# Up-projection panels of 256 gate columns, then 256 value columns, in a two-layer decoder step

**Profiler page.** The page is one execution under the profiler, slowest core; times in us unless marked ns, Lnnn a source line. Parts: engine busy times, 40 slices in busy tenths (PEclk is TensorE's granted clock), DMA queues, the critical chain, the costliest instruction groups (busy, mean ns, idle before and its releaser), DMA issues.

```text
span 1768.1 us, 25282 instructions
## 1 busy us (share of the span) xinstructions
PE 1589.8 (90%) x9377; PEld 1227.4 (69%) x9377; DVE 756.9 (43%) x1056; ACT 621.2 (35%) x1057; POOL 543.9 (31%) x464
## 2 busy tenths in 40 slices
PE   6679989986697998999999978999888999999997
PEld 4456656663475765767666656665578999999996
DVE  2460031124376867667776786006433221221221
ACT  2411233223224441444234343236433442342341
POOL 1211222210042332333333334330013444444443
PEclk9887998877798999999999989998999999999999
DMA  8564898643253888998997888641002233332322
GB/s 254 162 219 133 272 354 270 208 156 133 95 190 121 262 280 291 310 328 263 323 339 231 300 276 275 220 161 48 0 25 72 76 92 96 96 96 79 90 84 89
DMA packets 288755, 325.96 MB, mean 184 GB/s; under 512 B 13814, under 2 KB 205952, under 8 KB 288436
## 3 DMA queue, kind: packets, MB, share of 16 engines
q1 hardware_dynamic: 145800, 215.89, 36.6%
q10 hardware_dynamic: 140512, 100.67, 18.7%
q0 software_dynamic: 2320, 7.78, 1.2%
HBM read 315.48 MB, written 8.99 MB: 184 GB/s over the span
## 4 chain that ended last, share of the span: by engine, by line
PE 73%; DVE 10%; DMA 5%; ACT 5%; issue 3%; SPq 2%; POOL 1%; ACTq 0%; DVEq 0%; POOLq 0%
PE PS L526 49%; PE PS L542 4%; PE PS L569 2%; PE PS L485 2%; PE PS L839 2%; DMA wring<-w_ffn_up 2%; PE PS L475 2%; DVE scr L2037 1%; DVE hl_r L2044 1%; DVE prod L2311 1%; SPq L1272 1%; PE PS L587 1%; DVE scr L2316 1%; DMA vring<-cache_sb_v 1%; ACT parts L1469 1%
## 5 line engine op out<-in xcount | busy, mean ns | idle before, releaser
L1396 POOL TENSOR_TENSOR parts<-wring,parts 128x512 fp32r<-128x512 f32 (+1 forms) x400 | 519.0, 1299 | 1168.4 <-ACT parts L1469 1168.2
L526 PE MATMUL PS<-hh_r,parts 128*128 128x260 f32 (+1 forms) x2880 | 721.4, 339 | 20.9 <-DVE hl_r L2044 11.8
L526 PEld LDWEIGHTS PS<-hh_r,parts 128*128 128x128 f32 x2880 | 495.7, 192 | 113.6 <-issue 57.2
L1469 ACT ACTIVATE parts<-wring 128x512 fp32r<-128x512 f32 (+1 forms) x400 | 248.1, 622 | 840.6 <-PE PS L526 697.0
L526 PE MATMUL PS<-hl_r,parts 128*128 128x260 f32 (+1 forms) x1440 | 463.3, 334 | 0.0
L526 PEld LDWEIGHTS PS<-hl_r,parts 128*128 128x128 f32 x1440 | 276.1, 192 | 27.1 <-issue 1.7
L526 PE MATMUL PS<-E_r,parts 128*128 128x260 f32 (+1 forms) x1584 | 265.5, 328 | 4.4 <-issue 2.4
L526 PEld LDWEIGHTS PS<-E_r,parts 128*128 128x128 f32 x1584 | 230.4, 192 | 44.4 <-issue 20.9
L2311 DVE TENSOR_TENSOR prod<-kring,PS 128x1024 f32<-128x1024 f32 x128 | 150.1, 1214 | 30.4 <-DMA kring<-cache_sb_k 30.4
L2316 DVE TENSOR_REDUCE scr<-prod 128x16 f32<-128x1024 f32 x128 | 149.7, 1212 | 0.0
L2527 DVE TENSOR_TENSOR xT<-xT,PS 128x512 f32<-128x512 f32 (+1 forms) x64 | 44.2, 690 | 202.0 <-PE PS L526 202.0
(11 more groups left out here) (305 smaller groups left out, 1465.5 us busy)
## 6 DMA issues: line engine op xcount, KB each, us to landing
vring<-cache_sb_v SPq DMA_DIRECT2D x256, 256.0 KB, 4.1
kring<-cache_sb_k SPq DMA_DIRECT2D x256, 256.0 KB, 4.2
wring<-w_ffn_up ACTq DMA_DIRECT2D x88, 512.0 KB, 5.3
wring<-w_ffn_down ACTq DMA_DIRECT2D x16, 1024.0 KB, 5.6
kring<-w_ffn_up SPq DMA_DIRECT2D x12, 1024.0 KB, 10.2
vring<-w_ffn_up SPq DMA_DIRECT2D x10, 1024.0 KB, 9.3
wring<-w_in_gla ACTq DMA_DIRECT2D x8, 1024.0 KB, 6.6
wring<-w_out ACTq DMA_DIRECT2D x8, 1024.0 KB, 5.3
```

The lines of the kernel that those rows point to most:

```text
L526: last = mm(PS[:, bank + c, 0:w], parts[:, q, a, P * k:P * k + P], x[:, k0 + kk, o:o + w], start=(q == 0 and k == 0 and a == 0 and x is sr ...
L1396: gp.tensor_tensor(part_as(n, 1, src, w), src, part_as(n, 0, src, w), ALU.subtract).then_inc(wlo_ok, 1)
L1469: return fn(dst, src, ACT.Copy)
```

**Old kernel.**

| what | value |
|---|---|
| median of 3 timed executions | 1767.99 us (1766.39 to 1775.66) |
| span of the profiled execution | 1768.1 us |
| TensorE busy | 1589.8 us (90%) |
| VectorE / ScalarE / GpSimd busy | 756.9 / 621.2 / 543.9 us |
| DMA | 325.96 MB in 288,755 packets, mean 184 GB/s |
| chain that ended last | TensorE 73%, VectorE 10%, DMA 5%, ScalarE 5% of the span |
| in that chain, DMA wring<-w_ffn_up | 2% |

**Task.**

```python
D_MODEL, D_FF, FFN_CONV = 1024, 2816, 3

def conv_ffn(h, conv_prev, w_up, conv_w, conv_b, w_down):
    L = h.shape[1]
    up = h @ w_up                                   # (1024, 5632)
    gate, val = up[..., :D_FF], up[..., D_FF:]
    ext = jnp.concatenate([conv_prev.astype(gate.dtype), gate], axis=1)
    acc = conv_b
    for t in range(FFN_CONV):
        acc = acc + ext[:, t:t + L] * conv_w[t]
    y = (jax.nn.silu(acc) * val) @ w_down
    return y, ext[:, ext.shape[1] - (FFN_CONV - 1):]
```

**Patch.** One panel now holds 256 neighbouring gate columns (blocks f and f+1), and the panel after it the 256 value columns of the same two blocks. Each is one transfer of 1 KB rows, where there were two transfers of 512 B rows. The panels and pieces are as many as before; the pieces run gate f, gate f+1, value f, value f+1. The split into high and low parts of a block's activations moves with them: two pieces after the value piece for most blocks, and both blocks of the last pair together at a chunk's end.

```diff
-        UPS = [j for f0, nf, j0 in CHUNKS for j in range(j0, j0 + nf)]
...
-                        n += 32 if jj in UPS else 16
+                        n += 16
...
-        wu = [I["w_ffn_up"][l].rearrange("(k p) (c f n) -> p k c f n", p=P, c=2, n=P) for l in range(2)]
+        wu = [kw(I["w_ffn_up"][l]) for l in range(2)]
...
-                    for c in range(2):
-                        eng.dma_start(w256[:, :, P * c:P * c + P], wu[l][:, :, c, f0 + j - j0, :]).then_inc(arrived, 16)
+                    c = DFF * ((j - j0) % 2) + P * (f0 + (j - j0) // 2 * 2)
+                    eng.dma_start(w256, wu[l][:, :, c:c + PCOL]).then_inc(arrived, 16)
...
+                    for f in range(f0, f0 + nf, 2):
+                        for e in range(2):
+                            p, b = e, dense_bank(i, cols)
+                            ahead(base + i)
+                            piece_out(base + i)
+                            bank = dense_view(i, cols)
+                            copy(shaped(ext[p][:, 2:2 + w], cols), bank).then_inc(ga_ok, 1)
+                            fn(shaped(acc[p][:, 0:w], cols), bank, ACT.Identity, scale=c_conv(l, 2, f + e), bias=c_conv(l, 3, f + e)).then_inc(dense_free[b], 1)
+                            if f > f0:
+                                act_hi_of(f + e - 2, f0, i - 2)
...
+                        for e in range(2):
+                            ahead(base + i)
+                            act.wait_ge(gc_ok, NF * l + f + e + 1)
...
+                            fn(sg[e][:, 0:w], acc[e][:, 0:w], ACT.Silu).then_inc(ge_ok, 1)
+                            tables("silu")
+                            if f == f0 + nf - 2 and e:
+                                act_hi_of(f, f0, i - 1)
+                                act_hi_of(f + 1, f0, i)
...
```

More of the change, by code:

```diff
@@ L1868, in ffn @@
                 for c, (f0, nf, j0) in enumerate(CHUNKS):
[L1869 to L1891, removed]
@@ new lines, in ffn @@
+                    for f in range(f0, f0 + nf, 2):
[8 more added lines that the diff above has]
+                                act_hi_of(f + e - 2, f0, i - 2)
+                            if l == 0:
+                                at(S_POS + 8 + i)
+                            i += 1
+                        for e in range(2):
+                            ahead(base + i)
+                            act.wait_ge(gc_ok, NF * l + f + e + 1)
+                            if NF * l + f + e >= 2:
+                                act.wait_ge(act_ok, NF * l + f + e - 1)
+                            fn(sg[e][:, 0:w], acc[e][:, 0:w], ACT.Silu).then_inc(ge_ok, 1)
[3 more added lines that the diff above has]
+                                act_hi_of(f + 1, f0, i)
+                            if l == 0:
+                                at(S_POS + 8 + i)
+                            i += 1
@@ L2551, in ffn @@
                 for c, (f0, nf, j0) in enumerate(CHUNKS):
[L2552 to L2576, removed]
@@ new lines, in ffn @@
+                    for f in range(f0, f0 + nf, 2):
+                        for e in range(2):
+                            dve.wait_ge(ga_ok, NF * l + f + e + 1)
+                            dve.wait_ge(dense_free[dense_bank(i, cols)], dense_uses(l, "ffn", i))
+                            a = acc[e]
+                            link(stt(a[:, 0:SEQ], ext[e][:, 1:1 + SEQ], c_conv(l, 1, f + e), a[:, 0:SEQ], ALU.mult, ALU.add))
+                            if w == TOK:
+                                tt(a[:, SEQ:TOK], a[:, SEQ:TOK], pre[:, f + e, :], ALU.add)
+                            n = w - SEQ + 2
+                            copy(tails[:, f + e, 0:n], ext[e][:, SEQ:SEQ + n])
+                            stt(a[:, 0:SEQ], ext[e][:, 0:SEQ], c_conv(l, 0, f + e), a[:, 0:SEQ], ALU.mult, ALU.add).then_inc(gc_ok, 1)
+                            if f > f0:
+                                act_low_of(f + e - 2, f0)
+                            if l == 0:
+                                at(S_POS + 8 + i)
+                            i += 1
+                        for e in range(2):
+                            dve.wait_ge(ge_ok, NF * l + f + e + 1)
+                            piece_out(base + i)
+                            s = shaped(sg[e][:, 0:w], cols)
+                            tt(s, s, dense_view(i, cols), ALU.mult).then_inc(dense_free[dense_bank(i, cols)], 1)
+                            if f == f0 + nf - 2 and e:
+                                act_low_of(f, f0)
+                                act_low_of(f + 1, f0)
+                            if l == 0:
+                                at(S_POS + 8 + i)
+                            i += 1
```

**Outcome.** New time over old: 0.9912, so faster.

| | before | after |
|---|---|---|
| median of 14 timed executions | 1769.28 us | 1753.3 us |
| lowest to highest | 1755.75 to 1777.11 us | 1742.8 to 1761.14 us |
| span of the profiled execution | 1768.1 us | 1753.2 us |

The ratio of after to before is 0.9912, with a 95% interval of 0.9886 to 0.9939: 15.6 us less (0.0088 of 1769.28), between 10.8 and 20.2 us. The 14 executions of the kernel before include the three on which the forecast stood (1767.99 us).

What follows compares the result with a forecast made beforehand. The prediction took nearly full DMA engines to bind layer 0's FFN and TensorE layer 1's. From 1767.99 us it took 15 us for layer 0's rows, zero for order and layer 1: 1753 us, range 1734 to 1769.

Steps and rivals of the forecast that it cites:

- layer 1 gives nothing: Layer 1's FFN: TensorE busy all 100 us from 1400 to 1500, DMA share 0.32, so no change.
- the wait for panels in layer 0 is the removable part: Layer 0's FFN: ScalarE's 32.2 us in 8 waits for up-projection panels lies on the path; at most about 32 us removable.
- the engines' time given back sets the gain: Layer 0's weight transfers: DMA engines get back 13 us for 32 transfers, 18 us for 44; 15 us gain counted likeliest.
- nearly full engines are the condition: Layer 0's FFN: pages stream beside weights, DMA share 0.93 from 900 to 950; hence 15 us counted as likeliest.
- the order is worth zero: Layer 0's FFN pieces: first SiLU of a pair waits less for VectorE, two gate bodies stand together; zero for both.
- The way to the other side: Layer 0: larger weight packets delay pages, VectorE's 28.4 us K-page wait doubles, about 1781 us; slower by over 0.5%: chance 0.08.

**Why the prediction was right.**

The main cause of the measured gain of 15.6 us (ratio 0.9912) is the larger rows of the up-projection panels in layer 0's FFN, where K and V pages keep the DMA engines nearly full. With 1 KB rows and the old order of pieces the kernel gained 0.71%, about 12.6 us. With the new order and the old 512 B rows it gained 0.3%, about 5 us, with an interval (0.03% to 0.56%) that only just excludes nothing. On top of the order the rows moved the ratio from 0.997 to 0.9912, about 10 us, and their intervals (0.9944 to 0.9997 and 0.9886 to 0.9939) do not overlap; on top of the rows the order moved it from 0.9929 to 0.9912, about 3 us, within the noise. With the new order and 1 KB rows in two transfers a panel, as many as before, the ratio was 0.9931, so the number of transfers is not the main cause.

The ranking rests on the timed executions. One profiled execution of each does not give it: from the issue of layer 0's first up-projection panel to that of layer 1's last input panel they took 642.7 us before, 636.2 with the rows alone, 634.2 with the order alone and 630.5 with both, so there the order came off no worse than the rows. TensorE's granted clock from 560 to 985 was 0.98 before and 0.99 in the three others; 0.01 of 425 us is about 4 us, an estimate, and no run separates this share.

**That layer 1 gives nothing** held: TensorE is busy for 100.00 of 100 us from 1400 to 1500 before and after, with the DMA engines at 0.32 and 0.29. The fewer packets did not matter there: from layer 1's last input panel to the end the two traces differ by 1.4 us.

**That the wait for panels in layer 0 is the removable part, at most 32 us,** held as a bound. ScalarE's wait for them fell from 32.2 to 10.8 us, 21.4 us less; the kernel gained 15.6. But the wait is no measure of the gain: with the new order and the old rows one execution, the fastest of twelve, waited 28.0 us for panels and was as fast as the changed kernel.

**That the engines' time given back sets the gain** held in kind and was sized a little too high. The prediction counted 18 us of DMA time for layer 0, and 15 us as likeliest. The weight queue's share of the engines fell from 18.7% of 1768.1 us to 17.5% of 1753.2 us: 23.8 us for both layers, so 11.9 us for layer 0, close to the 12.6 us that the rows brought alone (7.6 to 17.3 by the interval, so the closeness may be chance). The records of single packets on the weight queue, averaged by size, show it from below:

```
kernel                      bytes   packets   mean ns
before                        512     90112      29.2
before                       1024     43008      49.5
after                        1024     88064      49.9
before, half of each page     512     90112      29.2
after, half of each page     1024     88064      50.5
```

Two packets of 512 B take 58.4 ns, one of 1 KB 49.9 ns: 15% less for the same bytes. For layer 0's 44 transfers of 512 KB that is 82.2 us of all 16 engines against 70.3, 12 us less. The prediction had 18 because it let the larger rows run at the rate of the page queue, 2.93 us per MB, and charged all of the difference to the 512 B rows; the 1 KB rows themselves come to 3.05 us per MB. The last two rows say more: with half of each page fetched the packets take about as long as before. The larger rows give back about the same engine time there, but no panel is waited for, and the two kernels lie 2.9 us apart.

By the Trainium skill, page "DMA: Bandwidth & Descriptors", section "Specifications", transfers of 512 B and more reach line rate; read as a rule for rows, the larger ones would have given back nothing. This trace does not agree: the 29.2 and 49.9 ns above decide. The same page, section "Why small descriptors are slow (HBM only)", gives each packet about 3 cycles on top of its 32-byte beats; that makes 38 cycles for two of 512 B against 35 for one of 1 KB, an estimate of 8% less. The trace shows the direction and about twice the size.

**That nearly full engines are the condition** held. With half of each page fetched, which brought the DMA share of the stage from 0.87 to 0.62, the 512 B panels were no longer waited for, and old and new panels lay 2.9 us apart (1748.52 and 1745.64 us) instead of 15.6.

**That the order is worth zero** was, by the medians, the other mis-sized term: it seems to be 3 to 5 us. The reason that the prediction gave for a gain, less waiting of SiLU for VectorE, had no object: in the trace before, ScalarE's idle time in front of these SiLUs and of their table loads was put down to no wait or to GpSimd, never to VectorE. That the forecast of 1753 us met the measured 1753.3 to the microsecond is luck: by the medians 15 for the rows was a little high and 0 for the order too low, and the intervals (7.6 to 17.3 us and 0.5 to 9.9 us) are too wide to size either closely.

**The way to the other side**, that larger weight packets push the pages aside and VectorE's 28.4 us of waiting for K pages double, did not come: it waited 22.2 us. The pages got more through in the same 500 us (111.95 MB against 109.88). That the larger rows made room for them is not shown: with the order alone and 512 B rows it was 111.13 MB, and with the rows alone the wait for K pages stayed at 28.2 us.

**What to carry to other kernels.**

Where a stage keeps the DMA engines nearly full, price a change of row length by engine time: packets times their mean duration at each size, divided by the 16 engines, for that stage alone. Then read from the stage who waits for whom; the same change was worth nothing here in a stage where TensorE is full and the DMA engines are at 0.3. Rank two parts of a change by repeated timings of each alone and not by one trace of each. To tell whether a wait for a transfer is the transfer's own or the crowd's, lighten the other traffic and see whether it goes away.

**What the runs showed beyond that.**

The new order needs fewer activation table loads on ScalarE: two SiLUs now stand in neighbouring pieces, so the exponentials and logarithms of the paged attention come between them less often. From the groups of lines of the changed kernel, ScalarE (count, busy us, mean ns, idle before):

```profile
L1463 ACT ACT_TABLE_LOAD x13 | 16.7, 1283 | 17.1 <-DVE scr L2346 8.4 <-DVE scr L2334 6.6 <-PEq L2747 0.8
L1885 ACT ACT_TABLE_LOAD x10 | 12.8, 1283 | 0.2
```

The same two lines of the kernel before, and its SiLUs:

```profile
L1465 ACT ACT_TABLE_LOAD x15 | 19.2, 1283 | 17.4 <-DVE scr L2333 8.8 <-DVE scr L2345 6.6 <-PEq L2744 0.8
L1885 ACT ACT_TABLE_LOAD x12 | 15.4, 1283 | 4.2 <-issue 3.7 <-POOL parts L1396 0.5
L1885 ACT ACTIVATE scr<-scr 128x512 f32<-128x512 f32 (+1 forms) x44 | 27.8, 632 | 10.4 <-issue 9.3 <-POOL parts L1396 1.0
```

Before, the loads were 15 and 12; with the new order and 512 B rows 13 and 10 times; with 1 KB rows and the old order again 15 and 12. Four loads of 1283 ns are 5.1 us, as much as the order seemed to bring. That they are the cause is not shown: no run took the loads away alone.
